# Weight splits ahead of the input copies, and a bias table written out once instead of twice

## What was changed

ScalarE makes the high parts of the first two weight tiles (of `pool_w`) before it squares the blocks of `h`, and VectorE makes their low parts before it copies the first turned block to `h`; both stood behind that work. The bias rows go from SBUF straight to `rel_scratch` in one DMA with 128 repeats of each row. SyncE issues it, behind the load of the table, after a wait for GpSimd's rows, and then waits for it to land before it issues the first load of FFN weights. Before, ScalarE wrote the rows to DRAM once, and later spread them from there.

```diff
-        self.rel_once_out = sem("rel_once_out")
...
-        rel_once = nc.dram_tensor("rel_once", [HEADS, REL_PITCH], F32, kind="Internal").ap()
...
                 sp.dma_start(m.table[:, :], a["rel_bias_table"].rearrange("b h -> h b")).then_inc(s.table_in, 16)
+            sp.wait_ge(s.rel_ready, 1)
+
+            sp.dma_start(rel_dram, m.rel[:, :].rearrange("h (o n) -> h o n", o=1).to_broadcast([HEADS, P, REL_PITCH]))\
+                .then_inc(s.rel_out, 16)
+            sp.wait_ge(s.rel_out, 16)
             load_ffn(0)
...
                     for d in range(NB):
                         y_hi(d, H_IN, Y_POOL0, ROW_MIX + 0, 0, TOK)
-                    act.wait_ge(s.rel_ready, 1)
-                    act.dma_start(rel_once, m.rel[:, :]).then_inc(s.rel_once_out, 16)
...
-            squares(s.h_ready, 0, m.h, m.x_square)
             for t in range(2):
                 split_hi(t, 0, 0, cols[t])
+            squares(s.h_ready, 0, m.h, m.x_square)
             pool_layer("pool0", H_POOL0, Y_FFN0, ROW_FFN + 0)
             act.wait_ge(s.lam_sums, 1)
             act.activation(m.lam_s[:, 2:4], m.lam_s[:, 0:2], ACT.Exp).then_inc(s.lam_exps, 1)
-            act.wait_ge(s.rel_once_out, 16)
-            act.dma_start(rel_dram, rel_once.rearrange("h (o n) -> h o n", o=1).to_broadcast([HEADS, P, REL_PITCH]))\
-                .then_inc(s.rel_out, 16)
...
+            for t in range(2):
+                split_lo(t, 0, 0, cols[t])
             dve.wait_ge(s.rows_turned, 1)
             dve.tensor_copy(m.h[:, :].rearrange("p (d n) -> p d n", d=NB)[:, :, 0:META],
                             ps[:, 6, 0:NB * META].rearrange("p (d n) -> p d n", d=NB))
...
             add_squares(R_POOL0, PAIRS - 1, m.x_square)
-            for t in range(2):
-                split_lo(t, 0, 0, cols[t])
             dve.wait_ge(s.rows_turned, NB + 2)
             dve.tensor_copy(m.vec[:, :], ps[:, 7, :]).then_inc(s.vec_ready, 1)
```

## The computation

```python
def reference(x, meta_tokens, ...):
    h = jnp.concatenate([meta, x], axis=1)
    for i in range(DEPTH):
        mixer, j = i % N_MIXERS, i // N_MIXERS
        y = rmsnorm(h, norm_mix_g[i])
        if mixer == 0:
            y = pool_mixer(y, pool_w[j], pool_b[j], pool_scale[j])
        elif mixer == 1:
            y = diff_attention(y, ..., rel_bias_table, lam_init)
        else:
            y = conformer_conv(y, ...)
        h = h + y
        h = h + swiglu_ffn(rmsnorm(h, norm_ffn_g[i]), ffn_w_gate[i], ffn_w_up[i], ffn_w_down[i])
    return rmsnorm(h[:, N_META:], final_norm_g)
```

## Where the time went without the edit

| what | before |
|---|---|
| median of three runs | 2283.84 us (2282.6 to 2285.46) |
| the profiled execution's own time | 2285.46 us |
| its span | 2283.7 us |
| TensorE busy | 2138.1 us, 94% |
| VectorE busy | 1190.4 us, 52% |
| ScalarE busy | 732.5 us, 32% |
| GpSimd busy | 268.7 us, 12% |
| mean granted TensorE clock | 0.966 |

### One profiled run, no edit

How to read it: one execution, slowest core, us unless ns; L and a number is a source line. 1 busy time by engine, 2 the same in 40 slices (tenths; PEclk the granted TensorE clock), 3 DMA queues, 4 the chain that set the end, 5 groups by cost and what they waited for, 6 DMA issues and landing times.

```text
span 2283.7 us, 40071 instructions
## 1 busy us (share of the span) xinstructions
PE 2138.1 (94%) x15574; PEld 2028.4 (89%) x15574; DVE 1190.4 (52%) x1900; ACT 732.5 (32%) x1214; POOL 268.7 (12%) x360
## 2 busy tenths in 40 slices
PE   5799999999998899999999996999999968999998
PEld 5699999998887799999999986999999966888886
DVE  6744443456676444444348896644443367444433
ACT  2334332234444233342225453222222213222221
POOL 4100001112122400000110001200001131000021
PEclk8899999999998999999999997999999988999999
DMA  3332323231111123332331110333322312333232
GB/s 100 121 92 76 91 74 102 87 115 47 42 53 53 47 84 92 92 92 67 99 94 55 44 49 19 93 92 92 86 75 84 97 56 67 100 99 92 83 90 76
DMA packets 339630, 180.87 MB, mean 79 GB/s; under 512 B 7068, under 2 KB 336797, under 8 KB 339558
## 3 DMA queue, kind: packets, MB, share of 16 engines
q1 hardware_dynamic: 337982, 175.01, 26.6%
q10 hardware_dynamic: 1048, 2.71, 0.3%
q0 software_dynamic: 528, 2.16, 0.3%
HBM read 177.74 MB, written 4.81 MB: 80 GB/s over the span
## 4 chain that ended last, share of the span: by engine, by line
PE 78%; DVE 10%; DVEq 5%; issue 4%; ACT 2%; POOLq 0%; DMA 0%; POOL 0%; SPq 0%; ACTq 0%
PE ps L644 74%; DVEq L1724 3%; DVE pool_s L1402 1%; DVE cv L1725 1%; DVE scores L1506 1%; PE ps L866 1%; PE ps L664 1%; ACT scores L1167 1%; DVE pooled L1413 1%; DVE w_lo L1305 1%; PE ps L707 1%; DVEq L1709 0%; PE ps L672 0%; DVE h L1423 0%; DVE weights L1526 0%
## 5 line engine op out<-in xcount | busy, mean ns | idle before, releaser
L644 PE MATMUL ps<-y_hi,w_hi 128*128 128x264 f32 (+1 forms) x3168 | 724.5, 301 | 63.6 <-DVE w_lo L1305 50.7
L644 PE MATMUL ps<-y_lo,w_hi 128*128 128x264 f32 (+1 forms) x3168 | 717.9, 299 | 0.0
L644 PE MATMUL ps<-y_hi,w_lo 128*128 128x264 f32 (+1 forms) x3168 | 716.0, 298 | 0.0
L644 PEld LDWEIGHTS ps<-y_hi,w_hi 128*128 128x128 f32 x3168 | 507.8, 190 | 88.8 <-issue 61.5
L644 PEld LDWEIGHTS ps<-y_lo,w_hi 128*128 128x128 f32 x3168 | 507.2, 190 | 15.3
L644 PEld LDWEIGHTS ps<-y_hi,w_lo 128*128 128x128 f32 x3168 | 506.5, 190 | 15.3
L1305 DVE TENSOR_TENSOR w_lo<-w_raw,w_hi 128x1024 fp32r<-128x1024 f32 (+3 forms) x376 | 436.3, 1193 | 158.1 <-ACT w_hi L1100 149.3
L1100 ACT ACTIVATE w_hi<-w_raw 128x1024 fp32r<-128x1024 f32 (+3 forms) x376 | 337.7, 930 | 208.3 <-PE ps L644 205.4
L644 PE MATMUL ps<-hid_hi,w_hi 128*128 128x264 f32 (+1 forms) x1232 | 283.8, 300 | 0.0
L644 PE MATMUL ps<-hid_hi,w_lo 128*128 128x264 f32 (+1 forms) x1232 | 283.5, 300 | 0.0
L644 PE MATMUL ps<-hid_lo,w_hi 128*128 128x264 f32 (+1 forms) x1232 | 283.4, 300 | 0.0
(11 more groups left out here) (222 smaller groups left out, 1933.6 us busy)
## 6 DMA issues: line engine op xcount, KB each, us to landing
w_raw<-in_ffn_w_gate SPq DMA_DIRECT2D x88, 512.0 KB, 3.9
w_raw<-in_ffn_w_up SPq DMA_DIRECT2D x88, 512.0 KB, 4.9
w_raw<-in_ffn_w_down SPq DMA_DIRECT2D x64, 384.0 KB, 3.5
w_raw<-in_ffn_w_down SPq DMA_DIRECT2D x64, 320.0 KB, 3.3
w_raw<-in_attn_w_qkv SPq DMA_DIRECT2D x16, 512.0 KB, 3.9
w_raw<-in_conv_w_in SPq DMA_DIRECT2D x16, 512.0 KB, 4.4
w_raw<-in_attn_w_qkv SPq DMA_DIRECT2D x16, 256.0 KB, 2.9
w_raw<-in_attn_w_o SPq DMA_DIRECT2D x8, 512.0 KB, 3.8
```

The source lines that it names most:

```text
L644: mm = pe.matmul(ps[:, bank + hf, 0:half], w[:, slot, col:col + P], x(hf), start=begin and w is m.w_hi and n == 0, stop=end and w is m.w_lo)
```

## Measured

| what | before | after |
|---|---|---|
| median of four runs | 2283.39 us (2282.6 to 2285.46) | 2313.18 us (2310.23 to 2314.36) |
| span of the profiled execution | 2283.7 us | 2313.5 us |
| TensorE busy | 2138.1 us | 2140.5 us |

A forecast was written before the change was run, and what follows sets the result against it. TensorE was taken to bound the whole program, but VectorE's chain its start; 2283.8 us plus 6.6 for the splits and nothing for the bias write gave 2290.4 us, range 2287.5 to 2295.0 us.

The forecast's parts named there:

- first step: Kernel start: moved splits make VectorE's copies wait for the pooling weights, so TensorE starts at 28.3 us, 6.6 us later.
- second: Bias write ahead of the FFN weight loads: lands in about 9.4 us, as before, and costs nothing and saves nothing.
- the stretch from there: VectorE, from its first copies until TensorE sums the squares: 11.0 us before, 9.0 us forecast to remain.
- nothing downstream gives the delay back: After the start: the pooling layer is a chain through VectorE and TensorE, so the 6.6 us stay in full.
- The slack left for the write: FFN weights: loads start near 41 us, and the first tile is not split before 57.6 us plus the delay.
- A write of over 30 us: Far-side case: a bias write out of only eight partitions this long would hold FFN0's weights back and cost more.

## Afterwards

### Why the prediction was right in its first step and wrong in its second

The main cause of the 29.8 us is the bias write. Read from only eight partitions of SBUF it ran at 50 GB/s, landed 55.6 us after its issue (26.57 to 82.2 us), and held the first FFN weights, so that VectorE stood still for 23.72 us. With the write in the same place and the same wait, but read from DRAM, the kernel took 2289.99 us (one execution) beside 2284.52 us before; with it read from 128 partitions of SBUF, 2287.89 beside 2284.74 us (one execution each). The other 6.06 us are the moved splits.

- **The moved splits put the landing of the pooling weights in front of VectorE's copies, for 6.6 us.** Right. TensorE's sums of squares began 6.06 us later in the trace: VectorE began its copies at 19.36 us, as forecast, and the stretch from there took 8.4 us, where 9.0 had been expected. With the splits alone moved the kernel took 2289.61 us beside 2284.52 us, a ratio of 1.0024 (1.0015 to 1.0034). That nothing downstream gives the delay back held in the changed kernel, but not in full with the splits alone: its trace was 6.8 us late at 476.8 us and only 3.2 us longer at the end, and from 500 to 800 us TensorE's granted clock was higher than before (1.00 and then 0.94, instead of 0.98 and 0.92).
- **The bias write costs nothing, since it lands in about 9.4 us "as before".** This is the step that failed, and it failed twice over. The 9.4 us belonged to another source: before, the 128 repeats were read from DRAM, and the packets then took 115 ns of an engine each; from eight partitions of SBUF they took 387 ns, 3.4 times as long. And the 9.4 us were too short for the old write as well: its rate before was 171 GB/s, at which 2.69 MB take 15.7 us, and its packets ran from 81.7 to 97.8 us. The bytes over a measured rate would have shown that the row could not be the end of the transfer. The same row read 9.6 us in the kernel after, where the write landed 55.6 us after its issue.
- **The slack left for the write.** The prediction had the bias rows ready at 30.9 us, the loads start near 41 us and the first of their low parts wanted at 57.6 us plus the delay of 6.6, about 64 us. The rows were ready earlier, at 26.5 us, which shortened the loss by luck. With the write read from DRAM that place came at 64.15 us, so the slack was judged rightly. A write of over 30 us was named as the way to a worse time, but given too little weight: that it was a new kind of transfer, with no row of its own in the profile, should have widened the range upwards.
- **The two costs are not a sum.** They came out as 6.06 + 23.72 us, but the write is a gate at a fixed time. With the bias write alone, and the splits back in place, the kernel took 2319.02 us: slower than with both. GpSimd finished the bias rows 4.1 us later there (at 30.6 instead of 26.5 us), the write was issued as much later, and VectorE's earlier start only made its wait longer, 34.45 us.
- **Not the wait.** With SyncE's wait taken away and the write left as it was, the kernel still took 2311.91 us (one execution): the loads behind the write in the queue came hardly sooner, and VectorE still stood still for 20.95 us.

From these eight partitions the write ran at 50 GB/s, and from all 128 at 407 GB/s. The Trainium skill, in "SBUF — State Buffer" under "Door 1: The DMA port swizzle", states that the rate of a DMA depends on how many of 16 ports its partitions reach, at about 27 GB/s each, and that partitions 0 to 3 share one port and 4 to 7 another. By these figures of the Trainium skill, in "SBUF — State Buffer", two ports would give an estimated 54 GB/s; the trace agrees, with 50 GB/s. Which ports the packets used no run here shows.

With the eight heads outermost the write used 46% to 51% of the time of 16 DMA engines, from DRAM and from SBUF alike, and with 128 partitions outermost 103.5%. So the number of engines explains none of the difference between the old write and the new one. The Trainium skill, in "DMA: Bandwidth & Descriptors" under "Why a DMA increments its semaphore by 16 and not by 1", states that the number of engines follows from the slowest dimension of the access patterns; the trace agrees.

### What to carry to other kernels

Before a DMA moves in front of loads that are needed, work out its length from bytes and a rate that the profile shows for the same kind of source, and check that rate against the DMA busy share; a printed landing time alone is not enough. Saving a trip through DRAM is no gain where the trip spreads the data: a broadcast that reads a few partitions many times is paid at the rate of those partitions, here 50 GB/s. And work that waits for a DMA belongs behind the work of the same engine that doesn't, even if it is first in the order of use.

### What the runs showed of the hardware that was not expected

- Eight partitions of SBUF as the source of a repeated write gave 50 GB/s, steady over 50 us; the same rows from 128 partitions gave 407 GB/s, and from DRAM 171 to 194 GB/s on half of the engines.
- With SyncE's wait left out and the slow write ahead in its queue, SyncE could hardly issue: one DMA instruction took 18.81 us and the next 28.64 us, where 0.4 us is usual.
- GpSimd's 31 small copies that build the bias rows took 10.3 us in the kernel before and 6.0 us in the kernel after. Apart from the first, most took 0.17 to 0.25 us. Ten in the kernel before took 0.66 to 0.74 us each, all from 22.6 to 29.3 us, while VectorE made `w_lo` and `y_lo`; in the kernel after three did, each beside one of VectorE's additions of squares (21.95, 23.77 and 25.58 us). With the bias write alone the copies took 10.3 us again, which moved the gate by 4.1 us. What slowed the copies was not tried.
